# A tenth place for expert weights in the residual's memory, a new order of the experts, and the expert loop written out on TensorE

**Profile.** How to read it: one execution, slowest core, us unless ns; L and a number is a source line. 1 busy time by engine, 2 the same in 40 slices (tenths; PEclk the granted TensorE clock), 3 DMA queues, 4 the chain that set the end, 5 groups by cost and what they waited for, 6 DMA issues and landing times.

```text
span 1468.8 us, 40388 instructions
## 1 busy us (share of the span) xinstructions
PE 1310.3 (89%) x16345; PEld 712.6 (49%) x16346; DVE 668.9 (46%) x1476; ACT 222.1 (15%) x487; POOL 67.9 (5%) x120
## 2 busy tenths in 40 slices
PE   5988979999999889989898987887978879999996
PEld 3455656466666544444444443433434334444543
DVE  2434557456642644444443443433423334445456
ACT  3135532311111110000000000000000000000002
POOL 2021410000011100000000000000000000000000
PEclk9999999999999899999999999999989999999999
DMA  9955992960294679898988999999999999999994
GB/s 320 353 180 179 371 401 99 372 204 1 65 363 191 258 296 429 343 428 357 429 357 378 386 428 429 428 429 428 429 429 429 428 429 429 429 428 428 428 428 175
DMA packets 66795, 506.39 MB, mean 345 GB/s; under 512 B 6720, under 2 KB 6984, under 8 KB 39892
## 3 DMA queue, kind: packets, MB, share of 16 engines
q1 hardware_dynamic: 59220, 482.82, 79.8%
q0 software_dynamic: 7520, 22.83, 4.8%
HBM read 500.52 MB, written 5.11 MB: 344 GB/s over the span
## 4 chain that ended last, share of the span: by engine, by line
PE 67%; DMA 24%; DVE 5%; issue 2%; ACT 1%; SPq 0%; POOL 0%; ACTq 0%; DVEq 0%
PE psum L635 63%; DMA region<-in_w_down 14%; DMA ring<-in_w_down 8%; PE psum L880 2%; DMA ring<-in_w_ada 1%; DVE rstd L1809 1%; DVE region L1414 1%; DVE small L1599 1%; PE psum L912 0%; DVE region L1559 0%; ACT ring L2515 0%; DVE small L1563 0%; DVE ring L1817 0%; ACT region L2316 0%; DVE region L1578 0%
## 5 line engine op out<-in xcount | busy, mean ns | idle before, releaser
L635 PE MATMUL psum<-ring,cT 128*32 128x256 f32 (+1 forms) x5440 | 344.7, 398 | 54.9 <-DMA ring<-in_w_gu 35.5
L635 PE MATMUL psum<-region 128*32 128x256 f32 (+9 forms) x3498 | 257.6, 395 | 25.1 <-DMA region<-in_w_down 20.6
L635 PEld LDWEIGHTS psum<-ring,cT 128*32 128x32 f32 x5440 | 172.4, 113 | 214.4 <-issue 72.0
L2069 DVE TENSOR_TENSOR region<-region,psum 128x1280 f32<-128x1280 f32 x108 | 160.7, 1488 | 250.2 <-PE psum L635 250.2
L635 PE MATMUL psum<-ring,region 128*32 128x256 f32 (+3 forms) x2656 | 201.6, 377 | 16.4 <-DMA ring<-in_w_down 13.9
L635 PEld LDWEIGHTS psum<-region 128*32 128x32 f32 (+6 forms) x3498 | 117.3, 114 | 144.0 <-issue 71.9
L635 PE MATMUL psum<-region,ring 128*128 128x320 f32 x576 | 164.2, 441 | 0.1
L635 PEld LDWEIGHTS psum<-ring,region 128*32 128x32 f32 (+2 forms) x2656 | 107.0, 118 | 97.2 <-issue 45.7
L635 PEld LDWEIGHTS psum<-region,ring 128*128 128x128 f32 x576 | 109.1, 193 | 49.3 <-issue 7.8
L635 PE MATMUL psum<-region,cT 128*32 128x256 f32 x1856 | 117.2, 395 | 11.6 <-DMA region<-in_w_gu 11.6
L2198 ACT ACTIVATE region<-psum 128x512 f32<-128x512 f32 (+9 forms) x175 | 78.9, 456 | 321.8 <-PE psum L635 231.2
(11 more groups left out here) (364 smaller groups left out, 835.1 us busy)
## 6 DMA issues: line engine op xcount, KB each, us to landing
ring<-in_w_gu SPq DMA_DIRECT2D x95, 2048.0 KB, 21.3
region<-in_w_gu SPq DMA_DIRECT2D x33, 2048.0 KB, 25.8
ring<-in_w_down SPq DMA_DIRECT2D x32, 2048.0 KB, 18.6
region<-in_w_down SPq DMA_DIRECT2D x32, 2048.0 KB, 18.3
ring<-in_w_in SPq DMA_DIRECT2D x9, 2048.0 KB, 17.0
ring<-in_cache_k SPq DMA_DIRECT2D x64, 256.0 KB, 4.9
ring<-in_cache_v POOLq DMA_DIRECT2D x64, 256.0 KB, 5.7
ring<-in_w_ada SPq DMA_DIRECT2D x8, 2048.0 KB, 13.4
```

The source lines that it names most:

```text
L635: return pe.matmul(out, lhsT, rhs, start=start, stop=stop, skip_group_check=True)
L2069: dve.tensor_tensor(acc_pairs[:, r], acc_pairs[:, r], psum[:, B_SUM:B_SUM + GROUPS, 0:NT], ALU.add)\
```

**Starting point.**

- time, median of 3 runs: 1477.24 us (1472.1 to 1478.53)
- the profiled execution's own time: 1470.45 us
- its span in the profile: 1468.8 us
- PE busy: 1310.3 us (89%)
- DVE busy: 668.9 us (46%)
- DMA: 506.39 MB, mean 345 GB/s
- chain that ended last: PE 67%, DMA 24%, DVE 5%
- places for units: 9

**Computes.**

```python
h = rmsnorm(x, g_norm2) * (1 + sc2) + sh2          # 320 tokens x 1024
logits = h @ w_router + b_router                    # 32 experts, top 4, softmax over the 4
for each expert e, for its tokens xb:
    gu = xb @ w_gu[e] + b_gu[e]                     # 1024 x 2048
    gate = minimum(gu[:, :1024], 7); up = clip(gu[:, 1024:], -7, 7)
    act = (up + 1) * gate * sigmoid(1.702 * gate)
    out[tokens] += w * (act @ w_down[e] + b_down[e])  # 1024 x 1024
x = x + gt2 * out
y = rmsnorm(x, g_final)
```

**Change tried.** A fourth further place, and so ten places in all, is made from the memory of the residual: `xT` becomes the front part of a place `x_place`; it is stored to DRAM (`x_kept`, 1.3 MB) before expert 1's fourth unit is sent there, and loaded back at the end, behind the last weights, into another place. The additions to the residual that lay in the last block now come behind it. The list of pairs begins with the middle ranks, and the pairs of the heaviest and lightest come in its second half. On TensorE the experts 1 to 31 are written out one after the other (each still with its loop over blocks) in place of the loop over groups of three; SyncE's loop takes five experts in place of three. The scratch memory for software DMA becomes 8192 bytes.

```diff
--- before.py
+++ after.py
@@ -45,9 +45,9 @@
 LIMIT, ALPHA = 7.0, 1.702
 BIG = -1e30
 RING = 6
-FURTHER = 3
+FURTHER = 4
 PLACES = RING + FURTHER
-PERIOD = 3
+PERIOD = 5
 REGION = 18120
 UNIT = 4096
 SLOTS = 32
@@ -59,7 +59,9 @@
 FIXED = 2
 LIGHT = [NE - 2 - i for i in range((NE - FIXED) // 2)]
 HEAVY = [FIXED + i for i in range((NE - FIXED) // 2)]
-RANK_AT = list(range(FIXED)) + [r for pair in zip(LIGHT, HEAVY) for r in pair][:NE - FIXED - 1] + [NE - 1]
+PAIRS = list(zip(LIGHT, HEAVY))
+MIDDLE = len(PAIRS) // 2
+RANK_AT = list(dict.fromkeys([*range(FIXED), *(r for pair in PAIRS[MIDDLE:] + PAIRS[:MIDDLE] for r in pair), NE - 1]))
 assert sorted(RANK_AT) == list(range(NE))
 
 
@@ -70,8 +72,7 @@
 AT_LATER = AT_BLOCKS + NE
 AT_ROUND = AT_LATER + 1
 AT_ORDER = AT_ROUND + N_LIST
-AT_EARLIER = AT_ORDER + NE
-N_INTS = AT_EARLIER + 1
+N_INTS = AT_ORDER + NE
 
 
 def const_pack():
@@ -162,7 +163,9 @@
 
 
         ring = sb("ring", [P, RING, UNIT])
-        xT = sb("xT", [P, KT, NT])
+        x_place = sb("x_place", [P, UNIT])
+        xT = x_place[:, 0:KT * NT].rearrange("p (k t) -> p k t", k=KT)
+        x_kept = nc.dram_tensor("x_kept", [P, KT * NT], F32, kind="Internal").ap()
         keep = sb("keep", [P, n_keep])
         vecT = sb("vecT", [P, 128])
         bias_hot = sb("bias_hot", [P, SLOTS], BF16)
@@ -278,7 +281,7 @@
         sg = G.take(KT, NT)
         mT = G.take(KT, NT)
 
-        OPEN = REGION + KT * NT - FURTHER * UNIT
+        OPEN = REGION + KT * NT - (FURTHER - 1) * UNIT
         HIGH = REGION + KT * NT - UNIT
 
         E = Area(0)
@@ -390,6 +393,8 @@
         table_in = sem("table_in")
         mrows_in = sem("mrows_in")
         rows_added = sem("rows_added")
+        x_out = sem("x_out")
+        x_back = sem("x_back")
         moe_in = sem("moe_in")
         h_shifted = sem("h_shifted")
         shift_spread = sem("shift_spread")
@@ -558,22 +563,26 @@
             slot_of[name], landed_at[name] = s, count[s]
         freed_by = {slot_of[name]: name for name, _ in units[-RING:]}
         order = [slot_of[(w, 0)] for w in ("upa", "gb0", "gb1", "upb", "wo0", "wo1")]
-        place_slot = [order[0], None, None] + order[1:] + [None]
+        place_slot = [order[0], None, None] + order[1:] + [None, None]
         further = iter(range(FURTHER))
         places = []
         for slot in place_slot:
             if slot is None:
                 i = next(further)
                 at = OPEN + UNIT * i
-                places.append((region[:, at:at + UNIT], further_landed[i], 0))
+                words = region[:, at:at + UNIT] if i < FURTHER - 1 else x_place[:]
+                places.append((words, further_landed[i], 0))
             else:
                 places.append((ring[:, slot, :], unit_landed[slot], count[slot]))
-        last_units = RING * (NE - 2) + 3
+        last_units = RING * (NE - 2) + 2
         fin_words = places[last_units % PLACES][0]
         fin_gain = fin_words[:, 0:D]
         fin_junk = fin_words[:, D:D + 512]
         fin_add = fin_words[:, D + 512:D + 1024]
         gain_pairs = fin_gain.rearrange("p (c r f) -> p r c f", r=2, f=P)
+
+        x_words = places[(last_units + 1) % PLACES][0][:, 0:KT * NT]
+        x_end = x_words.rearrange("p (k t) -> p k t", k=KT)
 
         def place(n):
             return places[n % PLACES]
@@ -1322,7 +1331,7 @@
 
             def blocks_to(k):
 
-                return pe.value_load(ints[0:1, bass.ds(k + AT_BLOCKS, 1)], min_val=1, max_val=MAX_BLOCKS)
+                return pe.value_load(ints[0:1, AT_BLOCKS + k:AT_BLOCKS + k + 1], min_val=1, max_val=MAX_BLOCKS)
 
             first = pe.alloc_register("first_expert_block")
             first_blocks = pe.value_load(ints[0:1, AT_BLOCKS:AT_BLOCKS + 1], min_val=1, max_val=MAX_BLOCKS)
@@ -1344,11 +1353,8 @@
                     gate_up(b, unit, count)
                     turn_and_down(b, unit, count)
 
-            with pe.Fori(0, (NE - 2) // PERIOD) as p:
-                for c in range(PERIOD):
-                    expert(p * PERIOD + (c + 1), RING * (c + 1),
-                           lambda n: p * (16 * RING * PERIOD // PLACES) + landed_count(n))
-            expert(NE - 1, RING * (NE - 1), landed_count)
+            for k in range(1, NE):
+                expert(k, RING * k, landed_count)
 
             blocks = later + 1
             pe.wait_ge(y_copied, blocks)
@@ -1366,7 +1372,7 @@
                     for j, (t0, n) in enumerate(TILES):
                         ready = groups["y", j, r][0] if r else 0
                         for m in range(c + 1) if c == ready else (c,) if c > ready else ():
-                            last = pe.transpose(outs[j][0:n, P * m:P * m + P], xT[:, 2 * m + r, t0:t0 + n], ident)
+                            last = pe.transpose(outs[j][0:n, P * m:P * m + P], x_end[:, 2 * m + r, t0:t0 + n], ident)
                         if c == KT // 2 - 1:
                             last.then_inc(full_sem("y", j, r), 1)
 
@@ -2003,8 +2009,6 @@
             step(dve.tensor_copy(by_place[0:NE, 0:3], bank("cum")[0:NE, 0:3]))
             step(dve.tensor_scalar(ints[0:1, AT_LATER:AT_LATER + 1], bank("cum")[0:1, 2 * NE - 1:2 * NE], -1.0,
                                    None, ALU.add))
-            dve.tensor_scalar(ints[0:1, AT_EARLIER:AT_EARLIER + 1], bank("cum")[0:1, 2 * NE - 1:2 * NE], -2.0, None,
-                              ALU.add)
             dve.tensor_copy(ints[0:1, AT_ORDER:AT_ORDER + NE], bank("cum")[0:1, 2 * NE:3 * NE])
             dve.tensor_copy(ints[0:1, AT_BLOCKS:AT_BLOCKS + NE], bank("cum")[0:1, NE:2 * NE])\
                 .then_inc(free_sem("cum"), 1)
@@ -2069,7 +2073,7 @@
                 dve.tensor_tensor(acc_pairs[:, r], acc_pairs[:, r], psum[:, B_SUM:B_SUM + GROUPS, 0:NT], ALU.add)\
                     .then_inc(added, 1)
 
-            def expert_block(b, next_column, this_expert, next_expert, this_round, first, last=False):
+            def expert_block(b, next_column, this_expert, next_expert, this_round, first):
 
                 dve.wait_ge(gathered, b + 1)
                 slots(next_column)
@@ -2081,11 +2085,6 @@
                 if not first:
                     add_sums(b - 1, 0)
                     add_sums(b - 1, 1)
-                if last:
-                    steps[0], steps[1] = 0, tail_step
-                    dve.wait_ge(added, 2 * b + 1)
-                    for c in range(4):
-                        add_prompt(0, acc_pairs[:, 0], c)
 
                 dve.wait_ge(gate_full, b + 1)
                 if not first:
@@ -2110,7 +2109,7 @@
                 slot_weights(b, this_round)
                 turn_gathered(b + 1, False)
 
-            def steady_block(b, last):
+            def steady_block(b):
 
                 next_column = dve.value_load(ints[0:1, bass.ds(b + (AT_COLUMN + 1), 1)], min_val=0,
                                              max_val=ROUNDS * NE - 1)
@@ -2118,10 +2117,10 @@
                 this_round = dve.value_load(ints[0:1, bass.ds(b + AT_ROUND, 1)], min_val=0, max_val=ROUNDS - 1)
                 next_expert = dve.value_load(ints[0:1, bass.ds(b + (AT_EXPERT + 1), 1)], min_val=0, max_val=NE)
                 expert_block(b, bass.ds(next_column, 1), bass.ds(this_expert, 1), bass.ds(next_expert, 1),
-                             bass.ds(this_round, 1), False, last)
+                             bass.ds(this_round, 1), False)
 
             gates = modT[:, 40:48, :].rearrange("p (c r) s -> p r c s", r=2)
-            x_pairs = xT[:].rearrange("p (c r) t -> p r c t", r=2)
+            x_pairs = x_end.rearrange("p (c r) t -> p r c t", r=2)
 
             def add_samples(r, src, part):
 
@@ -2143,15 +2142,16 @@
             for m in range(KT):
                 dve.wait_ge(*drained("bd", m))
             later = dve.value_load(ints[0:1, AT_LATER:AT_LATER + 1], min_val=NE - 1, max_val=MAX_BLOCKS - 1)
-            before_last = dve.value_load(ints[0:1, AT_EARLIER:AT_EARLIER + 1], min_val=NE - 2, max_val=MAX_BLOCKS - 2)
-            with dve.Fori(0, before_last) as p:
-                steady_block(p + 1, False)
-            steady_block(before_last + 1, True)
-            for r in range(2):
-                if r:
-                    for c in range(4):
-                        add_prompt(1, acc_pairs[:, 1], c)
-                add_samples(r, acc_pairs[:, r], r)
+            with dve.Fori(0, later) as p:
+                steady_block(p + 1)
+            steps[0], steps[1] = 0, tail_step
+            dve.wait_ge(x_back, 16)
+            dve.wait_ge(added, 2 * later + 1)
+            for c in range(4):
+                add_prompt(0, acc_pairs[:, 0], c)
+            add_samples(0, acc_pairs[:, 0], 0)
+            for c in range(4):
+                add_prompt(1, acc_pairs[:, 1], c)
             dve.memset(fin_ss, 1.0).then_inc(fin_ss_set, 1)
             dve.wait_ge(combined, 2 * later + 1)
             sums = psum[:, B_SUM:B_SUM + GROUPS, 0:NT]
@@ -2162,7 +2162,8 @@
             dve.wait_ge(*own(x2_ready))
 
```

(16 more changed lines are left out.)

**Outcome.** Faster: a run takes 0.73% less time than it did.

The changed kernel takes 1464.78 us (median of 6, 1463.89 to 1469.23) against 1477.34 us (median of 6, 1472.1 to 1480.97). The ratio is 0.9927, 95% interval 0.9902 to 0.9952. It is 0.7% faster, half of what was forecast.

What follows compares the result with a forecast made beforehand. Behind the first experts the weight stream was taken to bound the kernel, at 429 GB/s. Pauses 19.5 plus head start 4.9 minus 2 at the end gave about 22 us less: 1455 us, range 1446 to 1471.

Steps and rivals of the forecast that it cites:

- a further place shortens the pauses: Stream pauses at experts of three blocks: a tenth place lets one more unit, 4.9 us, flow, against 6.4 us missing per heavy pair.
- The step that failed first: Pauses at the four experts of three blocks: 7 us left of 26.4, first 3, others about 1.5 each; 19 to 20 gained.
- The second: Experts written out on TensorE: no term of their own in the sum; their code counted only as a risk of being slower.
- The rival: Written-out experts: TensorE pauses for new code, 2.5 us at 16 experts; gain gone, time near 1490 us; slower 0.06.
- The smaller terms: Start and end of the stream: 4.9 us gained by a unit sent early, 2 us lost behind the last weights.
- One unit more ahead at the start: Before 550 us, where the stream ran at 309 GB/s: the tenth unit is sent early, 4.9 us gained.
- The end: Behind the last weights: residual returns in 3 us, VectorE's sums wait for it, samples' sum moved; 2 us added.

**Why the prediction had the right direction and twice the size.**

The change was forecast at 22 us less, 1455 us. It measured 1464.78 us against 1477.34 us, ratio 0.9927 (0.9902 to 0.9952): 12.5 us less by the medians, 11 us by the ratio.

**The main cause: the tenth place shortens the pauses of the weight stream, and written-out code takes a part of that back.** Behind the first experts the kernel is bound by the stream of expert weights, at 428.5 GB/s. It stops only when every place is taken, which happens at the four experts of three blocks, because their units are given free in the third block alone. The missing bytes at those four were worth 27.7 us before and 15.3 us after; more code and a slower stream cost 4.8 us. With experts written out and the old order, nine places took 1485.06 us and ten took 1463.48 us: the place is worth 21.6 us there. That is the place with what came with it (the residual's store and return, SyncE's loop of five, the additions behind the last block, the smaller scratch memory), none of which was run by itself. The step of the prediction that a further place shortens the pauses held. That 21.6 lies near its 22 for the whole change is luck: 21.6 counts from a kernel that writing out had made 10.4 us slower. Counted from the kernel before, the same ten-place kernel is 11.2 us faster (1463.48 against 1474.68 us).

**The step that failed first: what would be left of the pauses.** The prediction left 7 us, 3 at the first expert of three blocks and about 1.5 at each other. Measured were 8.3 us at the first and 2.3 to 2.4 us at each other, so 8.3 us more. In the new order the first such expert comes behind seven experts of two blocks, written out at 29.6 us each, which is all but the stream's own pace (6 units at 4.9 us). TensorE came to it with no lead, waited up to 3.96 us for single units, and the granted clock was 0.82 over those 48 us; 32 matmuls took 3.64 us in place of 1.91. All of this lies between the stream's stop and its restart and lengthens the pause. The prediction had this expert "met with nothing ahead", but didn't price its blocks at the lower clock. Two other kernels with ten places support that cause: with the old order put back the first pause was 2.2 us, and with the new order but a TensorE that came to this expert late, its units waiting, it was 2.2 us too, both at a clock of 1.00.

How much of the measured time this step explains is less sure. With the old order put back the pauses came to 9.0 us, only 2 above the forecast, and from the first block to the end the trace is 5.2 us shorter (934.5 against 939.7 us), but the medians, 1463.48 and 1464.78 us, don't tell the two orders apart. The long first pause was seen in one execution, the slowest of six (1469.23 us, mean granted clock 0.952; the others 1463.89 to 1465.46 us, 0.959 to 0.961); whether the others had it is not known. With nine places the new order alone gave 0.9985 (0.9967 to 1.0004). So the order brought nothing that was measured.

**The second, and the one that stands in every ten-place kernel here: writing out was priced at nothing in the sum.** Before, TensorE's loop over three experts ran from 594 to 1442 us without one packet of code. Written out, code arrives for every expert: 88 packets and 1.44 MB instead of 35 and 0.57. In the stream's stage these 0.87 MB cost 2.0 us, and the saturated stream ran at 427.1 instead of 428.5 GB/s, 2.8 us more over 870. By itself, with nine places, writing out made the kernel 10.4 us slower (1485.06 us, ratio 1.0068, 1.0044 to 1.0092). In its trace 5.0 us of 8.3 are such code and slower stream and 3.3 us are longer pauses, in which TensorE ran at the lower clock between stop and restart (0.97 against 0.99 over the four pauses). Written out for the early half of the experts alone, where all those of three blocks are, it gave 1.006 (1.0041 to 1.008); for the late half 1.0015 (1.0001 to 1.003). So most of the cost goes with the early half, but not all of it has been found in the traces. With ten places TensorE is not starved in the other three pauses (clock 1.00, 2.3 to 2.4 us each), so the pause part doesn't arise there. Why the loop of three, a little slower per expert, meets shorter single waits at nine places is not settled.

**The rival had its sign right and its place wrong.** It said that the written-out code would make TensorE wait for instructions, 2.5 us at each of 16 experts (40 us on top of 1455 is 1495, not the 1490 that it gave). It doesn't: code comes while TensorE works, and in the changed kernel its idle time with nothing to wait for is at most 0.5 us at a time. What does stop it is a loop too large. With ten places and a loop over groups of five experts the kernel took 1476.5 us (ratio 0.9993, 0.997 to 1.0016): 7 us of standstill at each jump back, and the whole gain gone. A loop over experts has to come back to the same place, and with six units each and ten places that takes five experts. So writing out was the price of the place, and 11.7 us cheaper than the loop by the medians. The 53 more packets are 0.87 MB for 27 more experts in the code (31 stand there in place of 4), or 32 KB each; an estimate from that is 97 KB for three experts and 161 KB for five. The Trainium skill, "Runtime: NRT & Kernel Launch", section "Instruction fetch mechanics", gives TensorE's instruction memory as 128 KiB, between the two estimates. It also says that a jump to code outside the current window of two 16 KiB pages has to wait for a fetch. The loop of five, with its 7 us, agrees with that; the loop of three doesn't, as it jumped back over some 97 KB for 850 us with no packet of code and no such wait, and here the measurement decides. That the standstill is a wait for code is argued from the size and the packets; no wait of that name stands in the trace.

**The smaller terms held.** One unit more ahead at the start was forecast at 4.9 us; 40 us behind the first block's mark 140.85 MB had been moved, 1.31 of them the stored residual, against 137.76, so 1.78 MB or 4.2 us. The end was priced at 2 us. From the last weights to the end of the span it is some 25 us in both traces, about 0.5 us longer after, with VectorE waiting 1.86 us for the residual's return. But the residual's packets begin at 1438.5 us, before the last weights are in at 1442.1 us, and the 0.77 MB of them that came by then lengthen the stream by 1.8 us: 2.3 us in all.

In sum, from the first block on: pauses -12.4, head start -4.2, code +2.0, slower stream +2.8, end +2.3, together -9.5 us, against -9.7 us in the two traces.

**What to carry to other kernels.**

When a stream of loads bounds a kernel, look for the stretches in which it moves less than elsewhere: their missing bytes are most of the prize of more buffers, and with the old order kept one place of 4.9 us gave back 4 to 5 us at each stop (27.7 us to 9.0 over four). But between the stream's stop and its restart the consumer is on the critical path, so price its work there at the clock it will have after waiting, not at full speed. Count the code as well: here a loop body of three experts was repeated without a fetch, at 0.5 us for each jump, one of five stood still for 7 us at each jump, and written-out code was paid in stream bytes.

**What was not expected of the hardware.**

- A loop over three experts on TensorE ran for 850 us with no code fetched; over five experts it stood still for 6.7 to 7.1 us at each of five jumps back. Group ends in the loop of three cost 0.5 us (blocks 15.8 us apart in place of 15.3).
- Written out, the step from one block to the next took 14.5 and 15.1 us instead of 14.6 and 15.3, a faster TensorE in a kernel that became 10.4 us slower.
- The length of a single wait doesn't tell whether TensorE's clock falls: behind a wait of 2.31 us in the changed kernel 32 matmuls took 3.52 us, behind one of 2.96 us in the kernel before 1.93 us.
- The saturated stream was slower wherever code was fetched beside it: 428.5 GB/s with the loop of three, 427.1 written out with ten places, 427.0 with nine.
- The time ahead of the change, to the first expert's mark, ran from 519.4 to 528.6 us over the profiled executions, although that code is almost the same; the clock of the first 40 us (0.91 before, 0.83 after) is part of it.
